# Expert products of a mixture-of-experts layer: from split float32r products to plain 32-bit products of 32 tokens in four column groups

## The chip, the core and the metric

The program runs on one core of one Trainium2 chip. The metric is the device time of one execution in microseconds. A core has five engines with queues of their own: PE multiplies matrices into eight PSUM banks, DVE and ACT work element by element, POOL (GpSimd) here issues the indirect transfers, and SP issues the plain ones. The engines meet only through semaphores.

## The reference, cut to what matters

One trunk layer for 512 latent and 128 context tokens of width 1024: modulation, a mixer of an mLSTM and an S5 branch, and then a mixture of 16 experts of which each picks its own tokens. The last part is:

```python
def ec_moe(h, w_router, b_router, w1, w3, w2):
    B, T, D = h.shape
    cap = CAPACITY_FACTOR * T // N_EXPERTS
    aff = jax.nn.softmax((h @ w_router).astype(jnp.float32) + b_router.astype(jnp.float32), axis=-1)
    topv, topi = lax.top_k(jnp.swapaxes(aff, 1, 2), cap)
    xe = jax.vmap(lambda hb, ib: hb[ib])(h, topi)
    hid = jax.nn.silu(jnp.einsum('becd,edf->becf', xe, w1)) * jnp.einsum('becd,edf->becf', xe, w3)
    ye = jnp.einsum('becf,efd->becd', hid, w2) * topv[..., None].astype(h.dtype)
    return jax.vmap(lambda ib, yb: jnp.zeros((T, D), h.dtype).at[ib.reshape(-1)].add(yb.reshape(-1, D)))(topi, ye)
```

The capacity is 64 latent and 16 context tokens, so each expert multiplies 80 rows by three matrices of 1024 x 1536 float32 values (w1, w3: 1024 to 1536; w2: 1536 to 1024). All of it is float32. The weights of an expert are 18 MiB, those of all 16 are 302 MB.

## The kernel before

The program is a series of blocks. The last ones are the mixer's output products (L1297, with the first expert pieces already being loaded), a routing block (L1395 to L1483: softmax, top-k on DVE, the tokens written row by row to `h2` in DRAM), the expert block (L1486 to L1774), and a final block that reads `moe` back, normalises and writes the result.

**Tiling of the expert block.** An expert is cut into FG = 6 steps of 256 hidden columns. Each step has one piece of 1 MiB of w1, one of w3 and one of w2. The products are made in float32r, a 32-bit format of lower precision that PE streams in one pass: ACT copies the raw piece into `p_h` (`high`, L1692), DVE puts the remainder into `p_l` (`low`, L1737), and PE makes three products for each tile: high by high, high by low, low by high (`up` at L1661, 256 columns each, and `down` at L1634, 512 columns each). The 80 tokens are the stationary operand, the weights stream. The hidden tile of 80 x 256 is turned (L1644), split and then used by `down` one step later, which collects into banks 2 and 3 over the six steps.

**Order of the work.** Every engine's order is written by hand. PE's `step` is: w1 products, transposes of the hidden tile of the step before, w3 products, `down` of the step before. The x rows of the next expert are turned by `begin` (L1619) at the fourth step of the expert at work. The loop `Fori` over pairs of experts repeats one code. At step 1 of the next expert DVE's `take_y` (L1746, L1747) multiplies the two banks by the gate values and raises `y_ready`.

**Queues.** SP loads pieces (`load_piece`, L1232) into nine raw buffers in `place`; each load waits until DVE has split what lay there. POOL's queue alternates: `gather(e+2)` reads the 80 rows of expert e+2 from `h2` (L1587), `scatter(e)` adds the 80 rows of y to `moe` in DRAM (L1598). Gather waits until the x buffer has been turned (`x_turned`), scatter for `y_ready` and for the scatter before it:

```python
for e in range(E):
    if e + 2 < E:
        gather(e + 2)
    scatter(e)
```

## Time and profile before

| | us |
|---|---|
| median of 3 runs | 2079.59 |
| lowest and highest | 2067.19, 2079.82 |
| profiled execution | 2081.2 |
| its span | 2079.2 |

| engine | busy us | share |
|---|---|---|
| PE matmul | 1841.1 | 89% |
| PE weight load | 1409.1 | 68% |
| DVE | 1268.1 | 61% |
| ACT | 939.3 | 45% |
| POOL | 229.7 | 11% |

Busy times are of one profiled execution. The page also cuts the span into 40 slices of 52 us: a digit is the busy share in tenths, PEclk the clock that PE was granted, DMA the mean busy share of the 16 transfer engines. Matmul ends are modelled, so a row of matmuls is read by the distance of the starts rather than by its busy share. "Idle before, releaser" names what ended the wait ahead of an instruction, so far as the semaphores show it.

### The profile page before, as it was taken

What the parts mean: (1) busy time and instruction counts of PE and PEld (TensorE: products, weight loads), DVE (VectorE), ACT (ScalarE), POOL (GpSimd) and SP (SyncE); (2) the same over time, 40 slices, a digit from 0 to 9 for tenths busy, and PEclk for the clock granted to TensorE, in tenths of its full rate; (3) what the DMA queues carried; (4) which work ended last, traced back from release to release, by engine and by line L of the source; (5) the groups of instructions that cost most, each with busy time, mean ns of one, the idle gap of its engine ahead of it and who ended that gap; (6) DMA issues with size and microseconds to landing.
All of it is one profiled execution on the core that took longest, in us unless ns stands there. A gap on an engine that the chain in (4) does not pass through costs nothing. (4 is left out here: it accounts for less than half of the span.)

```text
span 2079.2 us, 26422 instructions
## 1 busy us (share of the span) xinstructions
PE 1841.1 (89%) x10520; PEld 1409.1 (68%) x10520; DVE 1268.1 (61%) x1649; ACT 939.3 (45%) x1207; POOL 229.7 (11%) x130
## 2 busy tenths in 40 slices
PE   7784586999898997799998399999999999999993
PEld 2353344456454554799997298888888888888882
DVE  4487963012112124255554688888888888888873
ACT  2341222121221213444443467777777777777761
POOL 2661620000000000000000101111111111111000
PEclk9886788999899897799999699999999999999997
DMA  9022135110202021111130399999999999999953
GB/s 371 25 68 91 51 96 173 67 41 1 101 0 91 11 81 51 42 72 71 61 125 19 142 342 376 379 380 378 374 375 378 372 379 377 375 378 375 367 194 108
DMA packets 66698, 403.15 MB, mean 194 GB/s; under 512 B 12084, under 2 KB 18740, under 8 KB 25284
## 3 DMA queue, kind: packets, MB, share of 16 engines
q1 hardware_dynamic: 61476, 384.36, 48.8%
q0 software_dynamic: 5152, 17.84, 3.1%
q8 instruction: 47, 0.77, 0.1%
q14 instruction: 23, 0.19, 0.0%
HBM read 383.47 MB, written 16.56 MB: 192 GB/s over the span
## 5 line engine op out<-in xcount | busy, mean ns | idle before, releaser
L1737 DVE TENSOR_TENSOR p_l<-place,p_h 128x2048 fp32r<-128x2048 f32 x288 | 650.4, 2286 | 97.5 <-ACT p_h L1692 97.5
L1692 ACT ACTIVATE p_h<-place 128x2048 fp32r<-128x2048 f32 x288 | 540.3, 1911 | 26.0 <-PEq L1391 20.9
L1661 PE MATMUL bank<-p_h,x_h 128*80 128x256 f32 x1536 | 433.8, 282 | 1.8 <-DVE x_l L1729 1.8
L1661 PE MATMUL bank<-p_l,x_h 128*80 128x256 f32 x1536 | 429.5, 280 | 0.0
L1661 PE MATMUL bank<-p_h,x_l 128*80 128x256 f32 x1536 | 427.7, 278 | 0.0
L1661 PEld LDWEIGHTS bank<-p_h,x_h 128*80 128x80 f32 x1536 | 227.6, 148 | 9.4 <-DVE x_l L1729 2.0
L1661 PEld LDWEIGHTS bank<-p_l,x_h 128*80 128x80 f32 x1536 | 227.9, 148 | 6.0
L1661 PEld LDWEIGHTS bank<-p_h,x_l 128*80 128x80 f32 x1536 | 227.8, 148 | 0.0
L1297 PE MATMUL bank<-a_h,w_h 128*128 128x320 f32 x576 | 184.3, 320 | 19.7 <-DVE w_l L1378 11.0
L1297 PE MATMUL bank<-a_l,w_h 128*128 128x320 f32 x576 | 181.4, 315 | 0.0
L1297 PE MATMUL bank<-a_h,w_l 128*128 128x320 f32 x576 | 181.1, 314 | 0.0
L1634 PE MATMUL bank<-p_h,hid_h 128*80 128x512 f32 x384 | 150.6, 392 | 1.9 <-DVE hid_l L1759 1.9
L1634 PE MATMUL bank<-p_h,hid_l 128*80 128x512 f32 x384 | 151.7, 395 | 0.0
L1634 PE MATMUL bank<-p_l,hid_h 128*80 128x512 f32 x384 | 150.3, 391 | 0.0
L988 PE MATMUL bank<-place,hT 128*128 128x512 f32 x320 | 138.0, 592 | 0.0
L1705 ACT ACTIVATE hid_h<-bank 128x160 fp32r<-128x160 f32 x96 | 29.2, 304 | 240.6 <-PE bank L1644 240.6
L1297 PEld LDWEIGHTS bank<-a_h,w_h 128*128 128x128 f32 x576 | 111.0, 193 | 26.4 <-DVE w_l L1378 12.7
L973 PE MATMUL bank<-hT,place 128*128 128x512 f32 x256 | 112.3, 600 | 2.2 <-PEq L854 2.2
L1297 PEld LDWEIGHTS bank<-a_l,w_h 128*128 128x128 f32 x576 | 111.4, 193 | 0.0
L988 PEld LDWEIGHTS bank<-place,hT 128*128 128x128 f32 x320 | 60.7, 190 | 74.8 <-issue 74.6
L1297 PEld LDWEIGHTS bank<-a_h,w_l 128*128 128x128 f32 x576 | 111.2, 193 | 0.0
L190 PE MATMUL bank<-place,cs 128*2 128x512 f32 x192 | 91.5, 633 | 10.9 <-DMA consts<-consts_dram 10.2
(338 smaller groups left out, 2400.3 us busy)
## 6 DMA issues: line engine op xcount, KB each, us to landing
place<-w_e_dram SPq DMA_DIRECT2D x288, 1024.0 KB, 7.6
place<-w_ada_dram SPq DMA_DIRECT2D x12, 2048.0 KB, 7.9
place<-w_qk_dram SPq DMA_DIRECT2D x4, 2048.0 KB, 7.9
place<-w_vo_dram SPq DMA_DIRECT2D x4, 2048.0 KB, 11.2
place<-w_gate_dram SPq DMA_DIRECT2D x4, 2048.0 KB, 7.5
place<-w_pAB_dram SPq DMA_DIRECT2D x4, 1536.0 KB, 6.5
place<-w_out_dram SPq DMA_DIRECT2D x2, 2048.0 KB, 7.7
xT<-xT_dram SPq DMA_DIRECT2D x1, 2560.0 KB, 18.3
```

Of the source, the lines that this page charges most:

```text
L190: mm = pe.matmul(PS[bank][0:2, :], cs[:, k, :], wslot(ada_at(c))[:, k, :], start=(k == 0), stop=(k == 7))
L973: mm = pe.matmul(PS[u % 2][:, :], w, hT[:, k, 0:LAT], start=(k == 0), stop=(k == 7))
L988: mm = pe.matmul(PS[u % 2][:, :], hT[:, k, t * P:(t + 1) * P], wslot(c)[:, k, :], start=(k == 0), stop=(k == 7))
L1297: mm = pe.matmul(PS[bank][:, 0:TH], wp[:, n % RING, j * P:(j + 1) * P], ap[:, n % RING, x * TH:(x + 1) * TH], start=(k == 0 and i == 0), s ...
L1634: mm = pe.matmul(PS[2 + x][0:CAP, :], (hid_h, hid_l)[a][:, q % 2, t * CAP:(t + 1) * CAP], w2p[b][:, t, x * 512:(x + 1) * 512], start=(q == ...
L1661: mm = pe.matmul(PS[q % 2][0:CAP, at:at + HF], (x_h, x_l)[a][:, u, k, :], wp[b][:, k, :], start=(k == 0 and j == 0), stop=(k == 7 and j == 2))
L1692: act.activation(parts(o, q, name)[0], raw(q, name), ACT.Copy).then_inc(sem(f"{name}_high"), 1)
L1705: act.activation(hid_h[:, q % 2, :], PS[6 + q % 2][:, 0:HC], ACT.Copy).then_inc(sem("hid_high"), 1)
L1737: dve.tensor_tensor(l, raw(q, name), h.bitcast(F32), ALU.subtract).then_inc(sem(f"{name}_split"), 1)
```

## The change

The expert block is written anew, in code without a loop.

- **Products.** x, the weights and the hidden tile stay plain float32 and are not split. PE's 128 columns are used as NG = 4 groups of TJ = 32. The 80 tokens become NJ = 3 sets of 32 (x is padded with zeros from 80 to 128). For each set, four successive matmuls write partitions 0, 32, 64 and 96 on: group g multiplies the same 32 tokens by columns 384 g to 384 g + 383 of w1 or w3, or columns 256 g on of w2.
- **Pieces.** Each matrix is cut into 4 pieces of 1.5 MiB, and a ring of NR = 10 holds them: five in `place`, five in the new `ring_tail`. Five are loaded in the mixer's last steps, the routing block starts with three more and issues two once `h2` is written. From the eleventh on SP waits for `piece_used`.
- **Order.** w1, w3 of expert e, then `down(e-1)` as a whole. x of e+1 is turned in the middle of w1 of e, the hidden tile of e in the middle of `down(e-1)`, now as 9 transposes of 128 x 128.
- **Output.** y lies in 12 blocks of up to 32 x 256; `take_y` has 12 operations instead of 2, and the gate values are laid out anew for it in `gvr`, by way of `topr`. The flag memset ahead of each scatter is gone.

The diff, cut to its core:

```diff
-FG = 6
 NRAW = 3
-FT = FF // P // FG
+NG, TJ, NJ = 4, 32, 3
+FC = FF // NG
+NR, PIECE, AHEAD_MOE = 10, 3072, 10
...
-        PLACE = {"w1": (2, 7, 4), "w3": (3, 8, 0), "w2": (6, 5, 1)}
-        def load_piece(sp, name, e, q):
...
+        moe_pieces = []
+        for e in range(E + 1):
+            for name in ("w1", "w3"):
+                moe_pieces += [(name, e, c) for c in range(4) if e < E]
+            moe_pieces += [("w2", e - 1, c) for c in range(4) if e]
+        piece_at = {x: n for n, x in enumerate(moe_pieces)}
+        flat = place[:].rearrange("p x n -> p (x n)")
+        SLOTS = (4096, 12288, 15360, 8192, 0)
+        ring_tail = []
+        def ring(n):
+            s = n % NR
+            if s < len(SLOTS):
+                return flat[:, SLOTS[s]:SLOTS[s] + PIECE]
+            return ring_tail[0][:, s - len(SLOTS), :]
+        def load_piece(sp, n):
+            name, e, c = moe_pieces[n]
+            sp.dma_start(ring(n), ar["w_e" + name[1]][e, c]).then_inc(sem(f"piece_in{n % NR}"), 16)
...
                 sp.wait_ge(sem("parts_ready"), ends["B3"])
...
+                for n in range(3):
+                    load_piece(sp, n)
                 sp.wait_ge(sem("parts_ready"), ends["O0"])
-                load_piece(sp, "w2", 0, 1)
+                load_piece(sp, 3)
+                sp.wait_ge(sem("parts_ready"), ends["O1"])
+                load_piece(sp, 4)
...
         moe = ctx.enter_context(ExitStack())
-        gval = sb("gval", [CAP, E], F32, moe)
+        gvr = sb("gvr", [P, NJ, E], F32, moe)
         gidx = sb("gidx", [CAP, E], I32, moe)
+        ring_tail.append(sb("ring_tail", [P, NR - len(SLOTS), PIECE], F32, moe))
...
+                for n in range(5, 8):
+                    load_piece(sp, n)
                 sp.wait_ge(sem("h2_out"), 16 * NT)
-                load_piece(sp, "w1", 0, 2)
-                load_piece(sp, "w3", 0, 2)
-                load_piece(sp, "w2", 0, 2)
+                for n in range(8, AHEAD_MOE):
+                    load_piece(sp, n)
...
+                for j in range(NJ):
+                    pe.transpose(PS[7][:, E * j:E * j + E], topr[:, j].rearrange("e g t -> e (g t)"), ident[0:E, 0:E])
+                pe.transpose(PS[7][0:CAP, NJ * E:NJ * E + E], topf[:], ident[0:E, 0:E]).then_inc(sem("top_turned"), 1)
...
+                v(dve.memset(topr[:], 0.0))
                 v(dve.tensor_copy(topf[:], topi[:]))
+                for j in range(NJ):
+                    n = min(TJ, CAP - TJ * j)
+                    dve.tensor_copy(topr[:, j, :, 0:n], bc(topv[:, TJ * j:TJ * j + n].unsqueeze(1), [E, NG, n]))
                 dve.tensor_scalar(topf[:, CAPL:CAP], topf[:, CAPL:CAP], float(LAT), None,
                                   ALU.add).then_inc(sem("top_ready"), 1)
...
+                dve.tensor_copy(gvr[:].rearrange("p j e -> p (j e)"), PS[7][:, 0:NJ * E])
+                dve.tensor_copy(gidx[:], PS[7][0:CAP, NJ * E:NJ * E + E])
...
+            x = sb("x", [P, 2, KD, TJ * NG], F32, st)
+            sl = sq[:].rearrange("p a b -> p (a b)")[:, 0:NJ * FC].rearrange("p (j f) -> p j f", j=NJ)
+            hid = sb("hid", [P, NJ, FC], F32, st)
+            hidT = sb("hidT", [P, 2, NJ, FC], F32, st)
...
-                def pieces(e, q):
...
+                for n in range(AHEAD_MOE, len(moe_pieces)):
+                    sp.wait_ge(sem("piece_used"), n - NR + 1)
+                    load_piece(sp, n)
...
-                    pool.memset(flag[:], 0.0).then_inc(sem("ys_free"), 1)
-                    pool.wait_ge(sem("ys_free"), e + 1)
                     pool.indirect_dma_start(out=ar["moe"][:, :],
                                             out_offset=bass.IndirectOffsetOnAxis(ap=gidx[:, e:e + 1], axis=0),
                                             in_=ys[:, e % 2, :], in_offset=None, compute_op=ALU.add
                                             ).then_inc(sem(f"y_out{e % 2}"), 16)
+                pool.memset(x[:, :, :, CAP:TJ * NG], 0.0).then_inc(sem("x_padded"), 1)
                 gather(0)
...
-            PARTS = ((0, 0), (0, 1), (1, 0))
             @block.tensor
             def _(pe):
-                def begin(i, u):
-                    pe.wait_ge(sem(f"xe_in{u}"), 16 * i + 16)
+                def turn_x(e):
+                    pe.wait_ge(sem(f"xe_in{e % 2}"), 16 * (e // 2 + 1))
+                    if e >= 3:
+                        pe.wait_ge(sem("y_ready"), e - 2)
                     for k in range(KD):
-                        mm = pe.transpose(PS[4 + k // 4][:, (k % 4) * CAP:(k % 4 + 1) * CAP],
-                                          xe[:, u, k * P:(k + 1) * P], ident[0:CAP, 0:CAP])
+                        mm = pe.transpose(PS[6 + k // 4][:, (k % 4) * CAP:(k % 4 + 1) * CAP],
+                                          xe[:, e % 2, k * P:(k + 1) * P], ident[0:CAP, 0:CAP])
                     mm.then_inc(sem("x_turned"), 1)
...
+                def have_piece(n):
+                    pe.wait_ge(sem(f"piece_in{n % NR}"), 16 * (n // NR + 1))
+                def up(name, e, bank):
+                    for c in range(4):
+                        n = piece_at[name, e, c]
+                        have_piece(n)
+                        w = ring(n)[:, 0:2 * FF].rearrange("p (k f) -> p k f", k=2)
+                        for k in range(2):
+                            for j in range(NJ):
+                                for g in range(NG):
+                                    mm = pe.matmul(PS[bank + j][TJ * g:TJ * g + TJ, 0:FC],
+                                                   x[:, e % 2, 2 * c + k, TJ * j:TJ * j + TJ],
+                                                   w[:, k, FC * g:FC * g + FC], start=(c == 0 and k == 0),
+                                                   stop=(c == 3 and k == 1))
+                        mm.then_inc(sem("piece_used"), 1)
+                        if name == "w1" and c == 1 and e + 1 < E:
+                            turn_x(e + 1)
+                    return mm
+                def turn_hid(e):
+                    pe.wait_ge(sem("hid_ready"), e + 1)
+                    for j in range(NJ):
+                        for b in range(3):
+                            mm = pe.transpose(PS[j][:, b * P:b * P + P], hid[:, j, b * P:b * P + P], ident)
                     mm.then_inc(sem("hid_turned"), 1)
...
+                def down(e):
+                    pe.wait_ge(sem("hidT_ready"), e + 1)
+                    if e:
+                        pe.wait_ge(sem("y_ready"), e)
+                    if e + 2 < E:
+                        pe.wait_ge(sem("x_ready"), e + 3)
+                    for c in range(4):
+                        n = piece_at["w2", e, c]
+                        have_piece(n)
+                        w = ring(n)[:, 0:3 * D].rearrange("p (t d) -> p t d", t=3)
+                        for b in range(3):
+                            for j in range(NJ):
+                                for g in range(NG):
+                                    mm = pe.matmul(PS[6 + j // 2][TJ * g:TJ * g + TJ, 256 * (j % 2):256 * (j % 2) + 256],
+                                                   hidT[:, e % 2, j, b * P + TJ * c:b * P + TJ * c + TJ],
+                                                   w[:, b, 256 * g:256 * g + 256],
+                                                   start=(c == 0 and b == 0 and j != 1), stop=(c == 3 and b == 2),
+                                                   skip_group_check=True)
+                        mm.then_inc(sem("piece_used"), 1)
+                        if c == 1 and e + 1 < E:
+                            turn_hid(e + 1)
+                turn_x(0)
+                for e in range(E):
+                    pe.wait_ge(sem("x_ready"), e + 1)
+                    if e:
+                        pe.wait_ge(sem("hidT_ready"), e)
+                    up("w1", e, 0)
+                    if e:
+                        pe.wait_ge(sem("hid_ready"), e)
+                    up("w3", e, 3)
+                    if e:
+                        down(e - 1)
+                    else:
+                        turn_hid(0)
+                down(E - 1)
             @block.scalar
             def _(act):
...
+                def take_x(e):
+                    act.wait_ge(sem("x_turned"), e + 1)
+                    if e == 0:
+                        act.wait_ge(sem("x_padded"), 1)
+                    if e >= 2:
+                        act.wait_ge(sem("piece_used"), piece_at["w3", e - 2, 3] + 1)
+                    for y in range(2):
+                        ins = act.activation(x[:, e % 2, 4 * y:4 * y + 4, 0:CAP],
+                                             PS[6 + y][:, 0:4 * CAP].rearrange("p (k c) -> p k c", k=4), ACT.Copy)
+                    ins.then_inc(sem("x_ready"), 1)
+                take_x(0)
+                for e in range(E):
+                    if e + 1 < E:
+                        take_x(e + 1)
+                    act.wait_ge(sem("piece_used"), piece_at["w1", e, 3] + 1)
+                    if e:
+                        act.wait_ge(sem("hid_ready"), e)
+                    for j in range(NJ):
+                        ins = act.activation(sl[:, j, :], PS[j][:, 0:FC], ACT.Silu)
+                    ins.then_inc(sem("silu_ready"), 1)
+                    act.wait_ge(sem("hid_turned"), e + 1)
+                    if e >= 2:
+                        act.wait_ge(sem("piece_used"), piece_at["w2", e - 2, 3] + 1)
+                    for j in range(NJ):
+                        ins = act.activation(hidT[:, e % 2, j, :], PS[j][:, 0:FC], ACT.Copy)
+                    ins.then_inc(sem("hidT_ready"), 1)
             @block.vector
             def _(dve):
...
+                def take_y(e):
+                    dve.wait_ge(sem("piece_used"), piece_at["w2", e, 3] + 1)
+                    if e >= 2:
+                        dve.wait_ge(sem(f"y_out{e % 2}"), 16 * (e // 2))
+                    for j in range(NJ):
+                        n = min(TJ, CAP - TJ * j)
+                        for g in range(NG):
+                            ins = dve.tensor_scalar(ys[TJ * j:TJ * j + n, e % 2, 256 * g:256 * g + 256],
+                                                    PS[6 + j // 2][TJ * g:TJ * g + n, 256 * (j % 2):256 * (j % 2) + 256],
+                                                    gvr[TJ * g:TJ * g + n, j, e:e + 1], None, ALU.mult)
+                    ins.then_inc(sem("y_ready"), 1)
+                for e in range(E):
+                    dve.wait_ge(sem("silu_ready"), e + 1)
+                    dve.wait_ge(sem("piece_used"), piece_at["w3", e, 3] + 1)
+                    if e:
+                        dve.wait_ge(sem("hid_turned"), e)
+                    for j in range(NJ):
+                        ins = dve.tensor_tensor(hid[:, j, :], sl[:, j, :], PS[3 + j][:, 0:FC], ALU.mult)
+                    ins.then_inc(sem("hid_ready"), 1)
+                    if e:
+                        take_y(e - 1)
+                take_y(E - 1)
         moe.close()
...
     arrays["w_out"] = np.stack([_rows_of(w_out[:, c:c + 512]) for c in range(0, D, 512)])
     arrays["w_glu"] = _rows_of(i["w_glu"][0])
     arrays["w_router"] = _rows_of(i["w_router"][0])
-    for n in ("w_e1", "w_e3"):
-        arrays[n] = i[n][0].reshape(E, KD, P, FG, FT * P).transpose(0, 3, 2, 1, 4).reshape(E, FG, P, KD * FT * P)
-    arrays["w_e2"] = i["w_e2"][0].reshape(E, FG, FT, P, D).transpose(0, 1, 3, 2, 4).reshape(E, FG, P, FT * D)
+    for n, k, w in (("w_e1", 2, FF), ("w_e3", 2, FF), ("w_e2", 3, D)):
+        arrays[n] = i[n][0].reshape(E, 4, k, P, w).transpose(0, 1, 3, 2, 4).reshape(E, 4, P, k * w)
     arrays = {k: np.ascontiguousarray(a) for k, a in arrays.items()}
     nc = bacc.Bacc("TRN2", target_bir_lowering=False, num_devices=1)
```

**Where the order moves.** Two places matter. First POOL's queue in the expert block (hT holds x and y rows, h_dram is `h2`). Before:

```order
L1587 DMA hT<-h_dram,gidx 80x1024 x2
L1587 DMA hT<-h_dram,gidx 80x1024 [waits x_turned]
L1596 MEMSET flag 1x1 [waits y_ready]
L1598 DMA moe_dram<-hT,gidx 640x1024 [waits ys_free]
L1587 DMA hT<-h_dram,gidx 80x1024 [waits x_turned]
```

And now:

```order
L1543 MEMSET x 128x16x48
L1530 DMA hT<-h_dram,gidx 80x1024 x2
L1530 DMA hT<-h_dram,gidx 80x1024 [waits x_turned]
L1538 DMA moe_dram<-hT,gidx 640x1024 [waits y_ready]
L1530 DMA hT<-h_dram,gidx 80x1024 [waits x_turned]
```

The order of gathers and scatters is the same; a memset of x's padding comes first and the flag is gone. The last row shown is the gather of expert 3 in both.

Second PE's queue. Before, at the head of the loop, the x transposes of expert 2i stand between the third and the fourth step of expert 2i - 1, three steps behind the last `down` of expert 2i - 2:

```order
L1634 MATMUL bank<-p_h,hid_l 80x512
L1549 UNCONDITIONAL_BRANCH
L1549 ISA
L1619 MATMUL bank<-consts,hT 128x80 [waits xe_in0]
L1619 MATMUL bank<-consts,hT 128x80 x7
L1654 ISA
L1657 REGISTER_ALU [waits hid_ready]
L1661 MATMUL bank<-p_h,x_h 80x256 [waits w1_split]
```

Now, the second half of `down(0)`, then w1 of expert 2 with the x transposes of expert 3 inside it:

```order
L1590 MATMUL bank<-consts,hid 128x128 [waits hid_ready]
L1590 MATMUL bank<-consts,hid 128x128 x8
L1606 MATMUL bank<-ring_tail,hidT 32x256 [waits piece_in8]
L1606 MATMUL bank<-ring_tail,hidT 32x256 x35
L1606 MATMUL bank<-ring_tail,hidT 32x256 [waits piece_in9]
L1606 MATMUL bank<-ring_tail,hidT 32x256 x35
L1576 MATMUL bank<-place,x 32x384 [waits piece_in0,hidT_ready,x_ready]
L1576 MATMUL bank<-place,x 32x384 x23
L1576 MATMUL bank<-place,x 32x384 [waits piece_in1]
L1576 MATMUL bank<-place,x 32x384 x23
L1561 MATMUL bank<-consts,hT 128x80 [waits y_ready,xe_in1]
L1561 MATMUL bank<-consts,hT 128x80 x7
```

The x transposes of expert 3 now stand two pieces behind the end of `down(0)`, and wait for the gather that POOL issues after the scatter of expert 0.

## Rows read from the trace of the kernel before

**Rows 1.** The page: span, busy parts, and slices of 52 us.

```profile
span 2079.2 us, 26422 instructions
...
PE   7784586999898997799998399999999999999993
...
DMA  9022135110202021111130399999999999999953
GB/s 371 25 68 91 51 96 173 67 41 1 101 0 91 11 81 51 42 72 71 61 125 19 142 342 376 379 380 378 374 375 378 372 379 377 375 378 375 367 194 108
```

**Rows 2.** Timeline (start, us, engine, line): first x transposes and last expert matmul.

```profile
1191.21 1.33 PE L1619 MATMUL bank<-consts,hT 80*128 80x80 f32 x8 [5.12 <-DMA hT<-h_dram,gidx]
...
2028.14 0.40 PE L1634 MATMUL bank<-p_h,hid_l 128*80 128x512 f32 x1
```

**Rows 3.** Busy time by stretch (columns above), near the start and in steady state.

```profile
core 0: us, PE busy (x) PEld busy (x) DVE busy (x) ACT busy (x) POOL busy (x), PEclk, DMA share, GB/s
30.00:40.00 10.00, 10.00 (x30) 5.48 (x30) 3.11 (x6) 5.58 (x8) 6.07 (x6) 0.83 1.03 430
1430.00:1481.60 51.60, 51.54 (x379) 45.32 (x378) 45.20 (x35) 36.63 (x32) 5.42 (x3) 1.00 1.00 378
```

**Rows 4.** Timeline of PE inside one step.

```profile
1500.00 0.28 PE L1661 MATMUL bank<-p_h,x_h 128*80 128x256 f32 x1
...
1501.63 0.28 PE L1661 MATMUL bank<-p_h,x_l 128*80 128x256 f32 x1
1501.75 0.39 PE L1634 MATMUL bank<-p_h,hid_h 128*80 128x512 f32 x1
...
1504.29 0.39 PE L1634 MATMUL bank<-p_h,hid_l 128*80 128x512 f32 x1
```

**Rows 5.** Timeline of POOL from the first scatter on.

```profile
1256.08 0.09 POOL L1596 MEMSET flag<- 1x1 f32 x1 [62.20 <-DVE hT L1747]
1256.45 3.46 POOL L1598 DMA_INDIRECT moe_dram<-hT,gidx  x1 [0.29 <-POOL flag L1596]
1260.22 1.87 POOL L1587 DMA_INDIRECT hT<-h_dram,gidx  x1 [0.30 <-issue]
1308.01 0.09 POOL L1596 MEMSET flag<- 1x1 f32 x1 [45.92 <-DVE hT L1747]
...
1359.94 0.09 POOL L1596 MEMSET flag<- 1x1 f32 x1 [45.93 <-DVE hT L1747]
```

**Rows 6.** Waits of SP's queue from 1300 to 1900 us (total, times, longest).

```profile
SPq L1232 <- DVE p_l L1737: 496.0, 208, 4.4
```

**Rows 7.** Costliest groups (count, busy us, mean ns, idle before).

```profile
L1737 DVE TENSOR_TENSOR p_l<-place,p_h 128x2048 fp32r<-128x2048 f32 x288 | 650.4, 2286 | 97.5 <-ACT p_h L1692 97.5
L1692 ACT ACTIVATE p_h<-place 128x2048 fp32r<-128x2048 f32 x288 | 540.3, 1911 | 26.0 <-PEq L1391 20.9
```

**Rows 8.** PE with plain 32-bit operands: one group of the page, four timeline rows.

```profile
L988 PE MATMUL bank<-place,hT 128*128 128x512 f32 x320 | 138.0, 592 | 0.0
...
421.90 4.46 PE L988 MATMUL bank<-place,hT 128*128 128x512 f32 x10
...
19.98 2.31 PE L190 MATMUL bank<-place,cs 128*2 128x512 f32 x5
...
112.82 1.89 PE L536 MATMUL bank<-consts,place 4*128 4x4 f32 x28
...
1159.02 1.97 PE L1429 MATMUL bank<-consts,hT 128*128 128x128 f32 x16
```

**Rows 9.** DVE and POOL by line: products, last copies of y, a memset.

```profile
L1755 DVE TENSOR_TENSOR hT<-hT,bank 80x256 f32<-80x256 f32 x96 | 39.3, 409 | 2.3 <-ACT hT L1700 2.3
...
2028.58 0.75 DVE L1746 TENSOR_SCALAR hT<-bank,gval 80x512 f32<-80x512 f32 x1 [3.10 <-PE bank L1634]
2029.24 0.74 DVE L1747 TENSOR_SCALAR hT<-bank,gval 80x512 f32<-80x512 f32 x1
...
L306 POOL MEMSET zero<- 128x1024 f32 x1 | 1.0, 955 | 0.0
```

**Rows 10.** Gather (L1587) and scatter (L1598) by line: issue, ns, and landing, us.

```profile
L1587 POOL DMA_INDIRECT hT<-h_dram,gidx x16: 975/1908/3032, 1187.4 to 1883.4; - x16
...
DMA to landing us min/median/max: 3.8/11.6/12.3
...
L1598 POOL DMA_INDIRECT moe_dram<-hT,gidx x16: 1417/3419/3464, 1256.5 to 2030.4; - x16
```

**Rows 11.** Stretches around PE's restart at 1191 us; the seventh value is PEclk.

```profile
1191.00:1193.00 2.00, 1.33 (x8) 1.09 (x8) 2.00 (x1) 0.42 (x2) 0.87 (x2) 0.50 0.51 106
1195.00:1197.00 2.00, 2.00 (x12) 2.00 (x11) 1.83 (x1) 0.14 (x1) 0.00 (x0) 0.50 1.06 309
1199.00:1201.00 2.00, 2.00 (x19) 2.00 (x18) 0.00 (x0) 1.88 (x1) 0.00 (x0) 1.00 1.04 283
```

203 lines of the change are left out of this document (2 added, 201 removed).

## The prediction

> **What bounds the kernel now.** I read the page by slices first: from slice 23 to 37 of 40 PE and DMA both stand at 9 and the rate at 367 to 380 GB/s [rows 1]. That is the expert stage, some 837 us of 2079: its first transpose starts at 1191.21 and its last matmul ends at 2028.14 + 0.40 = 2028.54 [rows 2]. Only this stage is rewritten. Three resources look full there: PE 99.9% busy, DMA share 1.00 at 378 GB/s, DVE 88% [rows 3]. A busy PE row proves little by itself, so I went to the starts. Fifteen matmuls of 256 columns start from 1500.00 to 1501.63, 0.116 us apart, and the twelve of 512 columns behind them from 1501.75 to 1504.29, 0.231 apart, with no gap between the two kinds [rows 4]. An expert has 288 of the first and 72 of the second: 33.4 + 16.6 = 50.0 us, plus 20 transposes of 0.067, 1.3: 51.3 (eight of them start 0.133 apart at half clock, (1.33 - 0.4) / 7 [rows 2]). One expert takes 1308.01 - 1256.08 = 51.93 us, and the next 51.93 again [rows 5]. So PE's pace is the expert's pace. Nobody waits for a weight transfer; it is SP that waits, 496 of 600 us, for buffers that DVE's splitting frees [rows 6]. The transfers are close behind all the same: an expert's 18 MiB (18.87 MB) at the 430 GB/s that the load at 30 to 40 us reached is 43.9 us, at 378 GB/s 49.9 [rows 3].
>
> **Removed.** The splitting of 18 pieces per expert, 1.91 us each on ACT and 2.29 on DVE [rows 7]. It lies beside PE, which waits for neither, so by itself it gives back nothing; it is the cover that other DVE work is judged against, and that work now has DVE nearly to itself. The flag memset (0.09 us) goes too.
>
> **Added on PE: the products.** Per expert 2 x 96 matmuls of 384 columns and 144 of 256 columns, all plain 32-bit, each with 32 stationary columns. A plain 32-bit matmul shows as two passes. Ten such passes of 512 columns take 4.46 us of which the last lasts 0.592 alone, so they start (4.46 - 0.592) / 9 = 0.430 us apart [rows 8]; 384 columns are then 0.322 and 256 columns 0.215 us. How far the four column groups run side by side is the open number. No row has two groups in use, so I bound it: not at all, 384 x 0.322 + 288 x 0.215 = 185.6 us an expert; all four at once, 30.9 + 15.5 = 46.4. Code order puts four matmuls with different groups in succession, which share neither result nor stationary columns, and I take four at once, the end to which the code's order is nearest. One row speaks for less: every plain 32-bit matmul stands as two passes (320 records for 160 calls), the second right behind the first [rows 8], so the second pass of one group is queued ahead of the first pass of the next. By the Trainium skill (PSUM — Partial Sum Buffer, "Engine vs sequencer instructions") matmuls "start and complete in program order". If that holds between groups, only two run at once and the total is that of rival B; no row here has two groups to test it.
>
> There is one floor: pairs of weight load and matmul that have next to nothing to stream (4 columns) still start (1.89 - 0.2) / 27 = 0.063 us apart [rows 8]. 0.322 / 4 = 0.081 stands above this, 0.215 / 4 = 0.054 does not, so the down product is 288 x 0.063 = 18.1, not 15.5. Transposes: x 8 of 80 columns at 0.067, 0.5; hidden 9 of 128 columns, at (1.97 - 0.27) / 15 = 0.113 each 1.0 [rows 8]. Changing four times between 32-column and full-width work: between nothing and one 0.23 us transpose each, say 0.9 together. **Sum on PE 51.4 us, bounds 48.0 and 52.** That alone is no gain over 51.9, and still above the transfers.
>
> **Moved: the gather.** This is the term that decides. GpSimd's queue keeps the order gather(e+2), scatter(e) [rows 5], but the products are now skewed by a whole expert: down(e) runs after the up products of e+1. Gather(e+3) stands behind scatter(e), scatter(e) waits for y(e), and y(e) is complete only after down(e). PE then starts w1(e+2), and after two of its pieces stands at turn_x(e+3), which wants that gather. Before, the same gather had almost a whole expert to land. Count from T, the end of down(e). PE reaches turn_x at T + 30.9 / 4 = T + 7.7. DVE first copies y in 12 operations of 256 columns (before 2 of 512): 0.41 each, the mean of its 80x256 products, 4.9 us [rows 9]. Scatter to gather issue on GpSimd: 1260.22 - 1256.45 = 3.8 [rows 5]. The gather lands 3.8 to 12.3 us after issue, median 11.6 beside full queues [rows 10]. So the rows are there at T + 12.5 to T + 20.3, and with the shortest scatter issue (1.42 instead of 3.4) at T + 10.5. **PE stands still for 2.8 to 12.6 us.** With PE stopped no buffer is freed and the queues drain, so I take a landing of 8 us: 9.0. In 13 of 16 experts, since gathers 0 to 2 are early. After an idle stretch PE starts at half clock: granted 0.50 (the 1.2 GHz level) from 1191 to past 1197, 1.00 after 1199 [rows 11]. That is seven us at half speed, 3.5 lost, after 20 us of rest; after nine I take 2.5, bounds 0 and 3.5.
>
> **Small things.** The ring starts with ten 1.5 MiB pieces, which covers the first expert. Turn_hid(0) waits for three DVE products, 2 us, once. At the end y takes 4.9 us instead of 1.4 [rows 9]: +3.5. Ahead of gather(0) stands a memset of 768 columns (0.955 x 0.75 = 0.7 [rows 9]), and DVE has four more little operations before top_ready: +1.5 together. The 3 copies of the hidden tile on ACT, its 3 products on DVE and the 12 copies of y hide under half a down product, 9 us, or under w1. If it did not, turn_hid would be late next.
>
> **Sum.** 16 x 51.4 + 13 x 11.5 + 2.5 (first x) + 2 = 976.4 against 837.3: +139. With 5: **2081.2 + 144 = 2225 us.** The profiled execution took 2081.2, its span plus 2.0, and lies 1.6 over the median of 2079.59 and 1.4 over the highest run. The forecast's own range: 16 x 50 + 13 x 2.8 + 5 gives about 2090, 16 x 52 + 13 x 16.1 + 5 about 2295.
>
> **Rival B: two groups at once, not four.** Each matmul's two passes stand next to each other in the queue and use the same group, so the second must wait until the first has streamed. If a start cannot overtake a waiting one, the next group's first pass begins with this second pass: one matmul per pass time. Then 192 x 0.322 + 144 x 0.215 = 92.8, + 2.4 = 95.2 an expert. PE reaches turn_x at T + 15.5, the gather is mostly there, and no stall is left. 2081.2 + 16 x 95.2 + 4.5 - 837.3 + 5 = **2777**, and with a weight load of 0.063 exposed in each matmul 3110. For it: the passes in twos [rows 8]. Against it: that a start must wait for the one ahead is seen here only within one group. The rule quoted above leads to this case.
>
> **Rival C: no overlap.** 185.6 + 2.4 = 188 an expert: 2081.2 + 3008 + 4.5 - 837.3 + 5 = **4261**. For it: five passes with only 2 stationary columns take 2.31 us, (2.31 - 0.59) / 4 = 0.43 apart, just like those with 128 [rows 8]; but that is one group alone.
>
> **Rival D, the other side: faster.** Four groups at once with the down product at 15.5, and the gather there in time. The place is turn_x; it decides at a stall of 51.9 - 48.0 = 3.9 us. With a y copy of half the length (2.4), a scatter issue of 1.4 and a landing of 3.8 the rows come at T + 7.9. Then the transfers or PE set 48 to 50: 2081.2 + 16 x 49 + 4.5 - 837.3 + 5 = **2037**. Against: every one of three numbers must be the shortest seen, or shorter. Between D and the forecast lies a stall of 3 to 4 us, which is the old time, 2065 to 2095.
>
> **Chances.** Forecast 0.48, its low end that equals the old time 0.08, D 0.07, B 0.31 (half of it below 2870), C and worse 0.06. The measurement tells about 1% (21 us) from no change. Faster by over 1%: 0.07. Within 1%: 0.08. Slower: 0.85. The range 2065 to 2870 holds the forecast, the even case, and the lower half of B: 0.48 + 0.08 + 0.02 + 0.2.
>
> **What will show it.** Passes of the up product: starts 0.08 us apart is the forecast, 0.16 B, 0.32 C. In the down product 0.063, or 0.054 if the floor was wrong. PE idle before the x transposes, released by the gather's DMA, 9 us thirteen times, with the granted clock falling to half after it. SP should wait for piece_used and PE for no piece. The transfers' rate should fall to 18.87 MB + 0.7 in 63 us, about 310 GB/s. The forecast is wrong if PE waits on piece_in, if pass starts are even and wider than 0.1 us, or if the gather lands within 5 us of issue.

## The result and the profile after

The changed kernel takes 2218.86 us, median of 4 runs (2217.16 to 2228.78), beside 2078.24 us (2067.19 to 2079.82, 4 runs) of the kernel before on the same chip. The ratio is 1.069, 95% interval 1.065 to 1.074: slower. The profiled execution is the highest of the four, 2228.78 us, span 2227.0. Of all executions reported below one was slow, 2088.5 us of the last kernel at a granted clock of 0.887 where its others have 0.93, and its ratio leaves that one out.

From the page of the changed kernel: the span, PE's and DVE's share, four of the slice rows (55.7 us a slice), and three groups. They are to be read beside [rows 1, 7].

```profile
span 2227.0 us, 34174 instructions
...
PE 1819.0 (82%) x15466; PEld 1046.4 (47%) x15466; DVE 651.1 (29%) x1349; ACT 406.0 (18%) x823; POOL 184.1 (8%) x115
...
PE   7866577999999977999975977777898777777982
...
PEclk9877887999898978999997988899998988898996
DMA  8113243102020111112227977888978877788832
GB/s 347 34 52 95 83 125 142 38 0 85 10 85 10 76 48 39 67 67 76 114 97 281 361 297 292 302 319 331 352 309 306 315 294 300 294 316 333 342 125 100
...
L1576 PE MATMUL bank<-place,x 128*32 128x384 f32 x3120 | 270.9, 507 | 0.9 <-ACT x L1639 0.9
...
L1606 PE MATMUL bank<-place,hidT 128*32 128x256 f32 x2304 | 127.9, 379 | 0.0
...
L1561 PE MATMUL bank<-consts,hT 80*128 80x80 f32 x128 | 20.2, 334 | 160.5 <-DMA hT<-h_dram,gidx 160.5
```

In the expert stage nothing is full any more: PE at 7 to 9 tenths, the granted clock at 8 to 9, the rate near 310 GB/s where it was 378. One group carries nearly all the lost time: ahead of the x transposes (L1561) PE stood idle 160.5 us in 14 waits, until the gather's rows had landed. The first wait, 5.6 us, lies ahead of the stage; the other thirteen are 11.2 to 12.7 us long, 11.9 on average. No other line of the stage has more than 6.1.

PE's timeline around one expert (start, us, engine, line, what, count, idle before it):

```profile
1472.96 7.92 PE L1576 MATMUL bank<-ring_tail,x 128*32 128x384 f32 x96
1492.13 1.33 PE L1561 MATMUL bank<-consts,hT 80*128 80x80 f32 x8 [11.24 <-DMA hT<-h_dram,gidx]
1493.39 9.09 PE L1576 MATMUL bank<-ring_tail,x 128*32 128x384 f32 x96
1502.30 15.65 PE L1576 MATMUL bank<-place,x 128*32 128x384 f32 x192
1517.78 4.06 PE L1606 MATMUL bank<-place,hidT 128*32 128x256 f32 x72
1521.66 4.06 PE L1606 MATMUL bank<-ring_tail,hidT 128*32 128x256 f32 x72
```

The 192 passes of w3 start over 1517.78 - 1502.30 = 15.48 us, 0.0806 us each; 72 passes of the down product over 3.88, 0.0539 each. That is a quarter of 0.322 and of 0.215: four column groups at work in both. The same expert's y copy on DVE and its scatter and gather on POOL:

```profile
1473.22 5.92 DVE L1670 TENSOR_SCALAR hT<-bank,gvr 32x256 f32<-32x256 f32 x12 [15.26 <-PE bank L1606]
```

```profile
1479.42 1.44 POOL L1538 DMA_INDIRECT moe_dram<-hT,gidx  x1 [60.02 <-DVE hT L1670]
1481.16 0.91 POOL L1530 DMA_INDIRECT hT<-h_dram,gidx  x1 [0.30 <-issue]
1541.03 1.44 POOL L1538 DMA_INDIRECT moe_dram<-hT,gidx  x1 [58.96 <-DVE hT L1670]
```

The chain of the prediction stands here link by link. Down ends at T = 1472.96, y is copied, the scatter is issued at T + 6.5, the gather at T + 8.2, and its rows are used at T + 19.2. PE had got there at T + 7.9. All gathers (L1530) from issue to landing:

```profile
DMA to landing us min/median/max: 4.1/11.5/12.4
```

Stretches from PE's stop to its restart (us, busy time and count of PE, PEld, DVE, ACT, POOL, then PEclk, DMA share, GB/s):

```profile
1482.00:1484.00 2.00, 0.00 (x0) 0.00 (x0) 0.00 (x0) 0.00 (x0) 0.07 (x1) 1.00 0.97 369
...
1488.00:1490.00 2.00, 0.00 (x0) 0.00 (x0) 0.00 (x0) 0.00 (x0) 0.00 (x0) 0.50 1.00 336
1490.00:1492.00 2.00, 0.00 (x0) 0.00 (x0) 0.00 (x0) 0.00 (x0) 0.00 (x0) 0.50 0.35 117
1492.00:1494.00 2.00, 1.87 (x12) 1.29 (x16) 0.00 (x0) 0.51 (x2) 0.00 (x0) 0.50 0.00 0
...
1496.00:1498.00 2.00, 2.00 (x32) 0.72 (x24) 0.00 (x0) 0.00 (x0) 0.00 (x0) 1.00 0.00 0
```

PE stopped at 1472.96 + 7.92 = 1480.88. The queues go on at full share to 1490 and run dry near 1491, because no buffer is freed any more. The gather's rows are there only then. Afterwards no transfer runs at all for a while, and PE's granted clock is at its lower level, 0.50.

### The profile page after: what moved, and what is told of

Same layout as the page of the kernel before. It is cut to its first block and busy times, and to the rows that moved or that the text cites. A ratio compares the mean times of both kernels' runs of the same rounds, so it can differ in the third digit from the quotient of the medians.

```text
span 2227.0 us, 34174 instructions
## 1 busy us (share of the span) xinstructions
PE 1819.0 (82%) x15466; PEld 1046.4 (47%) x15466; DVE 651.1 (29%) x1349; ACT 406.0 (18%) x823; POOL 184.1 (8%) x115
## 5 line engine op out<-in xcount | busy, mean ns | idle before, releaser
L1576 PE MATMUL bank<-place,x 128*32 128x384 f32 x3120 | 270.9, 507 | 0.9 <-ACT x L1639 0.9
L1576 PE MATMUL bank<-ring_tail,x 128*32 128x384 f32 x3024 | 257.9, 501 | 1.4 <-issue 1.4
L1681 DVE TENSOR_TENSOR hid<-sq,bank 128x384 f32<-128x384 f32 x48 | 23.7, 549 | 623.8 <-issue 546.6
L1311 PE MATMUL bank<-a_h,w_h 128*128 128x320 f32 x576 | 183.9, 319 | 20.2 <-DVE w_l L1392 11.5
L1576 PEld LDWEIGHTS bank<-place,x 128*32 128x32 f32 x3120 | 99.7, 114 | 161.6 <-issue 158.8
L1576 PEld LDWEIGHTS bank<-ring_tail,x 128*32 128x32 f32 x3024 | 95.6, 113 | 156.3 <-issue 155.5
L1670 DVE TENSOR_SCALAR hT<-bank,gvr 32x256 f32<-32x256 f32 (+1 forms) x192 | 92.2, 480 | 249.5 <-PE bank L1606 246.9
L1561 PE MATMUL bank<-consts,hT 80*128 80x80 f32 x128 | 20.2, 334 | 160.5 <-DMA hT<-h_dram,gidx 160.5
L1606 PE MATMUL bank<-ring_tail,hidT 128*32 128x256 f32 x2304 | 129.9, 384 | 6.1 <-issue 6.1
L1606 PE MATMUL bank<-place,hidT 128*32 128x256 f32 x2304 | 127.9, 379 | 0.0
L1606 PEld LDWEIGHTS bank<-ring_tail,hidT 128*32 128x32 f32 x2304 | 73.0, 111 | 60.2 <-issue 12.0
L1606 PEld LDWEIGHTS bank<-place,hidT 128*32 128x32 f32 x2304 | 71.7, 110 | 53.6 <-issue 5.1
L1561 PEld LDWEIGHTS bank<-consts,hT 80*128 80x128 f32 x128 | 16.5, 213 | 170.9 <-DMA hT<-h_dram,gidx 169.6
```

The source lines that it names most:

```text
L1311: mm = pe.matmul(PS[bank][:, 0:TH], wp[:, n % RING, j * P:(j + 1) * P], ap[:, n % RING, x * TH:(x + 1) * TH], start=(k == 0 and i == 0), s ...
L1561: mm = pe.transpose(PS[6 + k // 4][:, (k % 4) * CAP:(k % 4 + 1) * CAP], xe[:, e % 2, k * P:(k + 1) * P], ident[0:CAP, 0:CAP])
L1576: mm = pe.matmul(PS[bank + j][TJ * g:TJ * g + TJ, 0:FC], x[:, e % 2, 2 * c + k, TJ * j:TJ * j + TJ], w[:, k, FC * g:FC * g + FC], start=(c ...
L1606: mm = pe.matmul(PS[6 + j // 2][TJ * g:TJ * g + TJ, 256 * (j % 2):256 * (j % 2) + 256], hidT[:, e % 2, j, b * P + TJ * c:b * P + TJ * c + TJ],
L1670: ins = dve.tensor_scalar(ys[TJ * j:TJ * j + n, e % 2, 256 * g:256 * g + 256], PS[6 + j // 2][TJ * g:TJ * g + n, 256 * (j % 2):256 * (j % ...
L1681: ins = dve.tensor_tensor(hid[:, j, :], sl[:, j, :], PS[3 + j][:, 0:FC], ALU.mult)
```

## Experiments

**Gather ahead.** The gather goes one place forward, past the scatter.

```diff
                 gather(1)
+                gather(2)
                 for e in range(E):
-                    if e + 2 < E:
-                        gather(e + 2)
+                    if e + 3 < E:
+                        gather(e + 3)
```

> The changed kernel with POOL's queue reordered: the gather of expert e+3 stands ahead of the scatter of expert e, not behind it. Theory (PE stands still only because the gather is issued behind the scatter): no PE idle ahead of the x transposes, granted clock 1.00 through the stage, 160 us of waiting and some 14 x 1.8 us of half clock gone; PE's own 48.3 us per expert would give 2219 - 185 = 2034 us. If the weight transfers then hold the pace at 378 GB/s (50.5 us per expert), 2069. Rival (the gather only hides another wait, e.g. the copies of y or missing pieces): PE idles elsewhere by as much and the time stays above 2150.

Measured: 2035.59 us (2030.55 to 2041.79), ratio 0.982, interval 0.978 to 0.986. The theory's 2034 holds: the stall was more than the whole loss. PE's timeline, POOL's, and one stretch of 600 us:

```profile
1418.44 7.92 PE L1577 MATMUL bank<-ring_tail,x 128*32 128x384 f32 x96
1426.30 0.77 PE L1562 MATMUL bank<-consts,hT 80*128 80x80 f32 x8
1427.00 7.95 PE L1577 MATMUL bank<-ring_tail,x 128*32 128x384 f32 x96
...
1958.60 9.99 PE L1607 MATMUL bank<-ring_tail,hidT 128*32 128x256 f32 x144 [6.09 <-issue]
```

```profile
1376.29 1.43 POOL L1538 DMA_INDIRECT moe_dram<-hT,gidx  x1 [45.95 <-DVE hT L1671]
...
1424.90 1.44 POOL L1538 DMA_INDIRECT moe_dram<-hT,gidx  x1 [45.97 <-DVE hT L1671]
```

```profile
1300.00:1900.00 600.00, 600.00 (x8541) 287.83 (x8537) 88.41 (x183) 40.55 (x99) 27.27 (x23) 1.00 1.01 404
```

An expert takes 1424.90 - 1376.29 = 48.61 us, PE is never idle, its clock is full, and the transfers run at 404 GB/s.

**The consumer later.** Instead of the gather earlier, the x transposes are issued half an up product later.

```diff
-                        if name == "w1" and c == 1 and e + 1 < E:
+                        if name == "w3" and c == 1 and e + 1 < E:
```

> The changed kernel with POOL's order kept, but the x transposes of the next expert moved from behind two pieces of w1 to behind two pieces of w3. Theory: PE gets there 23.3 us after the end of the down product, the gather lands 19.2 us after it, so nothing is waited for and the time is that of the kernel with the gather ahead, 2034 to 2069. Rival (the gather lands when the loads in flight are through, so its landing moves with PE's pace): some 3 to 8 us of waiting are left per expert, 2080 to 2150.

Measured: 2033.17 us (2032.02 to 2042.29), ratio 0.982 (0.978 to 0.986). The same as the gather ahead: either end of the wait can be moved.

**The y copy halved.** ACT takes groups 2 and 3 of y, DVE groups 0 and 1.

```diff
+                def take_y(e):
...
+                        for g in range(NG // 2, NG):
+                            ins = act.activation(ys[TJ * j:TJ * j + n, e % 2, 256 * g:256 * g + 256],
...
-                        for g in range(NG):
+                        for g in range(NG // 2):
                             ins = dve.tensor_scalar(
```

> The changed kernel with half of the 12 copies of y moved to ACT (groups 2 and 3), POOL's order kept. Theory (the stall is a chain of copies, scatter issue, gather issue and landing, less 7.75 us): y is ready 2.9 us earlier, so the stall falls from 11.4 to 8.5 us and the time by 14 x 2.9 = 41 us to 2178. Rival (the gather lands only when the weight loads ahead of it are through): the landing takes as much longer as the issue is earlier, 2219.

Measured: 2195.23 us (2192.52 to 2202.3), ratio 1.058 (1.054 to 1.063): 23.6 us less than the changed kernel, where the theory said 41 and its rival nothing. DVE's part, the next x transposes, and the gathers' landing:

```profile
1458.90 2.92 DVE L1689 TENSOR_SCALAR hT<-bank,gvr 32x256 f32<-32x256 f32 x6 [15.26 <-PE bank L1609]
```

```profile
1477.08 1.33 PE L1563 MATMUL bank<-consts,hT 80*128 80x80 f32 x8 [10.51 <-DMA hT<-h_dram,gidx]
```

```profile
DMA to landing us min/median/max: 3.9/12.7/13.3
```

The copy is 3.0 us shorter, but the landing grows from 11.5 to 12.7, and the sum of the stalls falls only from 160.5 to 143.0. The other 6 us of the gain fit the end, where y is on the path twice ("Once only" in the account below): the wait ahead of the last down product is 3.19 us instead of 6.09, and behind that product the kernel takes 52.6 us instead of 55.5. So the landing is no fixed delay: issued earlier, the gather lands later after its issue. That it then meets more loads still ahead of it is the likely reason.

**No loads.** In two kernels only the first ten pieces are loaded and 182 of 192 loads are left out, so the products run on stale weights: once with the gather ahead, once with the gather where the change has it.

```diff
-                for n in range(AHEAD_MOE, len(moe_pieces)):
-                    sp.wait_ge(sem("piece_used"), n - NR + 1)
-                    load_piece(sp, n)
+                sp.wait_ge(sem("piece_used"), len(moe_pieces))
...
-                    pe.wait_ge(sem(f"piece_in{n % NR}"), 16 * (n // NR + 1))
+                    pe.wait_ge(sem(f"piece_in{n % NR}"), 16)
```

> The kernel with the gather ahead of the scatter, and only the first ten weight pieces loaded; all later products use what lies in the ring. Left out: 182 of the 192 loads. It measures PE's own pace. Theory: 31.0 + 15.5 + 1.7 = 48.2 to 48.5 us per expert, 2034 us. Against the run with loads this tells how much the transfers cost: if that one is at 2034 too, nothing; if it is at 2069, 2.2 us per expert.

> The changed kernel as it is (scatter ahead of the gather), with only the first ten weight pieces loaded. It takes the weight loads from beside the gather. Theory: the gather lands in 4.1 us, the shortest seen, instead of 11.5, PE waits 5.9 + 0.6 + 1.8 + 4.1 - 7.75 = 4.6 us per expert, time 2100 to 2115. Rival (landing is a property of the gather, whatever runs beside it): 11 us as now, 2219.

Measured: 2033.95 us with the gather ahead, one run, against 2035.59 with all loads. At 404 GB/s the transfers cost nothing; PE alone sets 48.6 us. With the gather in its place 2128.82, one run, above the expected 2100 to 2115. Its x transposes, the passes behind them, and the landing:

```profile
1449.57 1.33 PE L1559 MATMUL bank<-consts,hT 80*128 80x80 f32 x8 [5.23 <-DMA hT<-h_dram,gidx]
1450.83 10.42 PE L1574 MATMUL bank<-ring_tail,x 128*32 128x384 f32 x96
```

```profile
DMA to landing us min/median/max: 4.0/4.9/5.3
```

On queues without weight loads a gather lands in 4.9 us. The other 6.6 of the 11.5 are the weight loads. My expectation had the stall too small, 4.6 us where the thirteen are 5.3 on average, and left out most of the clock: here the 96 passes take 10.42 us instead of 7.92. That is one restart of thirteen, and they differ. Against undisturbed rows of as many passes, the passes behind a stall of 5.1 to 5.5 us took 1.2 to 2.6 us longer, 1.8 on average; in the changed kernel, behind 11.2 to 12.7 us, 1.0 to 2.6, 1.7 on average. A stall half as long cost as much clock.

**The groups in another order.** Four kernels change nothing but the loops around the products. Per k the changed kernel goes through the groups fastest (0 1 2 3, for three token tiles). "In turn" finishes a group first, 3 matmuls or 6 passes in a row. "Two groups" lets 0 and 1 alternate for six matmuls, then 2 and 3. "Group by piece" and "pairs by piece" do the same over a whole piece: 12 passes in a row in one group (18 in the down product), or 24 (36) in a pair.

```diff
-                            for j in range(NJ):
-                                for g in range(NG):
+                            for g in range(NG):
+                                for j in range(NJ):
```

> The changed kernel with the two inner loops of the products swapped: three matmuls in column group 0, then three in group 1, and so on. Same matmuls, same number. Theory (only neighbours in the queue run side by side): passes start one by one 0.32 us apart inside a group, 150 to 186 us of products per expert, time 3800 to 4260. Rival (each group has a queue of its own, deep enough for six passes, or starts overtake freely): the pace stays near 0.08 us per pass and the time near 2219.

> The changed kernel with the order of matmuls such that only two column groups alternate for six matmuls, then the other two. Theory (as many passes run at once as neighbours in the queue have different groups): passes start in twos 0.32 us apart, 93 us of products per expert, no wait for the gather, time about 2790. Rival (the hardware overlaps whatever is queued): near 2219.

Measured: in turn 2454.51 us, two groups 2242.91, one run each. Program order of starts (4260 and 2790) fell in both. In the two-groups kernel a pass of 384 columns took 0.081 us as in the changed kernel, here 236 of them in (19.58 - 0.49) / 235:

```profile
1231.21 19.58 PE L1576 MATMUL bank<-place,x 128*32 128x384 f32 x236
```

But "order makes no difference" fell too, with the groups in turn: 232 passes of that kernel's up product start over 26.49 - 0.49 = 26.0 us, 0.113 each, 2.8 groups at work. Its weight loads on PE (PEld), then those of the changed kernel, where they come in fours:

```profile
1410.15 0.17 PEld L1576 LDWEIGHTS bank<-ring_tail,x 128*32 128x32 f32 x4 [0.18 <-issue]
1410.50 0.14 PEld L1576 LDWEIGHTS bank<-ring_tail,x 128*32 128x32 f32 x2 [0.18 <-issue]
1410.83 0.17 PEld L1576 LDWEIGHTS bank<-ring_tail,x 128*32 128x32 f32 x4 [0.18 <-issue]
```

```profile
1199.24 0.12 PEld L1576 LDWEIGHTS bank<-place,x 128*32 128x32 f32 x4 [0.20 <-issue]
1199.56 0.12 PEld L1576 LDWEIGHTS bank<-place,x 128*32 128x32 f32 x4 [0.20 <-issue]
```

Each row begins one pass time (0.322) after the last. In turn there are 4 and 2, then again 4 and 2: six passes in two pass times.

> All products of one column group over a whole piece, then the next group: 12 passes in a row in one group in w1 and w3, 18 in w2 (6 in the kernel with groups in turn). Theory, a limited reach: TensorE starts a pass as soon as its group is free, past passes that still wait, but looks only some 8 to 12 passes ahead. With groups in turn 6 passes in a row gave 2.8 groups at work; with 12 it would be 1.7 to 2.0 groups (0.322 / 1.85 = 0.17 us per pass of 384 columns), with 18 about 1.4 to 2.0 (0.12 per pass of 256). Per expert 384 x 0.17 + 288 x 0.12 + 2.2 = 102, no stall at turn_x (PE comes there 17 us after the end of down): 2034 + 16 x (102 - 48.6) = 2890 us, range 2750 to 3150. Rival, each group has its own long queue: 12 in a row lose little more than 6 did, 2450 to 2500 us. Rival, starts in program order: one group at work, 4260 us.

Measured: 3444.56 us, one run. No number of mine held: neither the reach of 8 to 12 passes (2750 to 3150), nor a long queue per group, nor program order. The pattern of the loads shows how it ran:

```profile
1739.97 0.14 PEld L1576 LDWEIGHTS bank<-ring_tail,x 128*32 128x32 f32 x2 [0.18 <-issue]
1740.32 0.11 PEld L1576 LDWEIGHTS bank<-ring_tail,x 128*32 128x32 f32 x1 [0.21 <-issue]
...
1741.61 0.11 PEld L1576 LDWEIGHTS bank<-ring_tail,x 128*32 128x32 f32 x1 [0.21 <-issue]
1741.94 0.14 PEld L1576 LDWEIGHTS bank<-ring_tail,x 128*32 128x32 f32 x3 [0.21 <-issue]
1742.26 0.14 PEld L1576 LDWEIGHTS bank<-ring_tail,x 128*32 128x32 f32 x2 [0.18 <-issue]
1742.58 0.14 PEld L1576 LDWEIGHTS bank<-ring_tail,x 128*32 128x32 f32 x2 [0.18 <-issue]
```

From 1739.97 to 1742.58 there are 12 passes (2, five times 1, 3, 2) in 2.61 us, 8.1 pass times: 12 in a row cost 8, and 6 in a row cost 2. The next group can start when about four passes of the one before are left. The two-groups kernel, with 6 passes for each of two groups, fits that too. From this I formed the theory of the last experiment, a waiting place of four passes for each group.

> Groups 0 and 1 alternate for a whole piece (24 passes in w1 and w3, 36 in w2), then groups 2 and 3. Theory, formed from the three orders before: passes leave the program in order into a waiting place of their group, which holds four (the running one included), and only when that place is full does the next pass, of whatever group, have to wait. So n passes in a row in one group cost n - 4 pass times: 2 for 6 (seen 2.1), 8 for 12 (seen 8.1), 14 for 18 (seen 14.6). With pairs 12 + 12 passes cost 12 - 4 = 8 pass times instead of 12, three groups at work: 24 x 0.322 / 8 ... that is 0.108 us per pass of 384 columns; 18 + 18 cost 14, 2.57 groups, 0.084 per pass of 256. An expert 384 x 0.108 + 288 x 0.084 + 2.2 = 67.9 us plus a stall at turn_x of about 6 as with the groups in turn: about 2450 us, range 2400 to 2500. Rival, one common reach of four passes for all groups: 2.35 and 2.2 groups, 0.137 and 0.098, 83 us an expert and a stall of 3: about 2625 us. Rival, a pair is enough for full overlap as with six in a row: 2240 us.

Measured: 2487.45 us, one run, inside the theory's 2400 to 2500; the common reach (2625) and the pair that is enough (2240) fall.

```profile
1415.57 25.66 PE L1576 MATMUL bank<-ring_tail,x 128*32 128x384 f32 x228
...
1455.06 12.61 PE L1606 MATMUL bank<-place,hidT 128*32 128x256 f32 x138
```

The up passes start (25.66 - 0.49) / 227 = 0.111 us apart (0.108 expected), the down passes (12.61 - 0.38) / 137 = 0.089 (0.084): 3 and 6% over what was expected by the rule. That the rule is the mechanism is not shown; it describes the four orders.

**The kernel before without its third product.** Its split products are p_h·x_h, p_h·x_l and p_l·x_h; here p_h·x_l is left out, and its like in the down product.

```diff
-            PARTS = ((0, 0), (0, 1), (1, 0))
+            PARTS = ((0, 0), (0, 1))
```

> The kernel before, with the third of the three split products (x or hidden low by weight high) left out, all else as it is. Theory (PE's pace was the expert's pace at 51.9 us): PE needs some 35 us, and the next bound sets in: the transfers at about 50 us or DVE at 47.5 us per expert, so the time falls by 16 x 2 to 16 x 4, to 2015 to 2048. Rival (the transfers were the bound already): 2079 unchanged.

Measured: 1993.79 us (1991.82 to 2000.73), ratio 0.962 (0.958 to 0.966), below my range.

```profile
1300.00:1900.00 600.00, 493.26 (x3293) 385.07 (x3291) 579.57 (x434) 467.13 (x405) 65.41 (x37) 1.00 1.02 409
```

PE is busy 493 of 600 us and the transfers run at 409 GB/s, against 378 in [rows 3]. So 378 was PE's pace handed on to SP and not the queues' limit. An expert takes 47.0 us here (scatters at 1330.16, 1377.28, 1424.09 and 1471.19 us), and DVE is busy 579.57 of the 600, 97%; SP still waits 488 of them for buffers that DVE's splitting frees, and ACT only 15 for transfers. So DVE's pace is the next one, and 409 is not shown to be the queues' limit either. My expectation had DVE right at 47.5 and the transfers too slow at 50.

**The best version.** The gather ahead and the halved y copy together.

> Gather one expert earlier together with half of the y copies on ACT. Without a stall at turn_x the y copy is on the path only once, behind the last down product. There the change of y copies alone showed 2.9 us of copying instead of 5.9 us, so 2035.6 - 3.0 = 2032.6 us, ratio to the kernel before about 0.979 (range 2028 to 2040). PE stays the bound: 48.6 us an expert, no wait from the second expert to the last. Rival: ACT, which now waits for the end of down(e-2) before it takes x(e+1), hands the x tiles or the hidden tile over late; then PE shows idle time ahead of w1 or of the hidden transposes, 0.5 to 2 us an expert, and the time is 2045 to 2068.

Measured: 2029.63 us, median of 4 runs (2027.23 to 2088.5), ratio 0.977, interval 0.974 to 0.981. The theory holds. Of the kernels that leave no product out it has the shortest time, 2.3% under the kernel before; that it also beats the gather ahead alone (2035.59, ratio 0.982) is not shown by the times, for the intervals overlap. The traces show two terms shorter: the last copy by 3.0 us, and the wait ahead of the last down product by 2.9. From the first x transposes to the end the profiled execution is 5.0 us shorter (844.0 instead of 849.0).

```profile
1957.67 9.66 PE L1610 MATMUL bank<-ring_tail,hidT 128*32 128x256 f32 x144 [3.19 <-DVE hT L1690]
```

## Why the prediction was right

The forecast was 2225 us against 2218.86, and its mechanism, the gather behind the scatter, is the right one: without it the kernel gains 43 us instead of losing 141. But the near hit owes much to errors that cancel, and that is luck. The stated range of 2065 to 2870 us also holds an unchanged time, so being inside it says little; the value and the mechanism are what was tested. The expert stage (first x transposes to the end of the last down product) was forecast as 976.4 us; in the trace it is 2171.54 - 1193.65 = 977.9. Its terms, with the kernel with the gather ahead as the measure for PE alone (stage 1182.57 to 1976.36, 793.8 us):

| term | forecast | measured |
|---|---|---|
| 16 experts on PE | 16 x 51.4 = 822.4 | 16 x 48.61 = 777.8 |
| stall at turn_x | 13 x 9.0 = 117.0 | 160.5 - 5.6 = 154.9 |
| clock after the stall | 13 x 2.5 = 32.5 | 977.9 - 793.8 - 154.9 = 29.2 |
| once only | 2.5 + 2 = 4.5 | 793.8 - 777.8 = 16.0 |
| sum | 976.4 | 977.9 |

(The 5.6 us are the first x transposes' wait, which lies ahead of the stage. The clock's 29.2 and the 16.0 are what the other numbers leave, not rows of their own.)

**Removed: right for PE, not for GpSimd.** PE waited next to nothing for the splitting, and its end gave PE no time directly. But GpSimd has issued its indirect transfers in less than half the time since: an expert's scatter took 3.42 us and its gather 1.91 before, 1.44 and 0.91 after the change. The last scatter before shows that the flag memset is not the reason, for it stands ahead of that one too; what is different there is that DVE has nothing left to split.

```profile
1983.51 3.42 POOL L1598 DMA_INDIRECT moe_dram<-hT,gidx  x1 [0.28 <-POOL flag L1596]
2030.04 0.09 POOL L1596 MEMSET flag<- 1x1 f32 x1 [43.11 <-DVE hT L1747]
2030.41 1.42 POOL L1598 DMA_INDIRECT moe_dram<-hT,gidx  x1 [0.28 <-POOL flag L1596]
```

No run takes the splitting away by itself, so that it is DVE's work beside it is likely and not shown.

**Four groups side by side: right.** 0.0806 us per pass, to the digit. What the prediction held against it was that second passes queued ahead would hold the next group back; they do not, as long as few of them wait in a row. Rival B rested on the Trainium skill (PSUM — Partial Sum Buffer, "Engine vs sequencer instructions"), by which matmuls "start and complete in program order". Taken of passes, as the prediction took it, that gives 2777 us for the changed kernel and 2790 for the two-groups kernel, and they take 2218.86 and 2242.91. Taken of whole matmuls it would allow the changed kernel's pace, for four neighbours in four groups can start together; the changed kernel alone doesn't decide that. The other orders do. With starts of whole matmuls in order, 24 passes would need 8 pass times in the two-groups kernel and 16 with the groups in turn, by my estimate from 0.322 us a pass 0.107 and 0.215 us for each; measured are 0.081 and 0.113. So between column groups the runs do not agree with the rule either way; within a group nothing here speaks against it.

**The floor of 0.063 us: wrong.** It came from matmuls of 4 columns in one group [rows 8] and was applied where the four groups overlap. Measured is 0.0539 per pass, so 15.5 us and not 18.1 an expert. The upper value was taken, and the lower was true. With the changeovers also smaller than put (48.61 - 31.0 - 15.5 - 1.8 = 0.3, not 0.9) the PE term was 45 us too high in all.

**The stall: right place, too small.** Of its links the y copy takes 5.92 us, not 4.9: 0.41 was the mean of products of 80x256 in the kernel before, and the copies of 32 partitions go at 0.48 each. The scatter's issue takes 1.44, less than the 3.4 taken, so with two gaps of 0.3 the gather is issued at T + 8.2 and not T + 8.7. The landing was mis-sized: I took 8 us because the queues drain when PE stops, and it was 11.5. They do drain, but only as fast as they can carry what is already queued. The stretches show the queues at full share for 9 of the 11 us of PE's rest; the no-loads kernel shows a landing of 4.9 us without the loads. PE's stop hardly shortens the landing: with the gather ahead, where the transfers never stop, the median is 12.5, and it was 11.6 in the kernel before. So 19.2 - 7.9 = 11.3 us here and 11.9 on average, against 9.0. The stated 2.8 to 12.6 just misses the longest, 12.7; its upper end was worked out with the median landing, not the longest. How the gather's packets share the queues with the loads stays open; that it lands with the drain's end is seen in the changed kernel and in the one with the halved copy.

**The clock: about right.** 29.2 / 13 = 2.2 us per stall, 2.5 forecast. The rows bear it out: the eight transposes take 1.33 us instead of 0.77, and the passes behind them 1.7 longer on average.

**Once only: too small.** The first experts' loss at half clock and hand-overs were counted. Not counted was that the last two down products follow each other with no up product between, so down(15) waits for the copy of y(14): 6.09 us in the trace. The profile puts it down to "issue"; that it is the copy shows in the halved one, where it is 3.19 and the releaser is named.

**Small things.** Behind the last down product the time rose from 2079.2 - 2028.5 = 50.7 to 2227.0 - 2171.5 = 55.5 us, 4.8, where 3.5 was put for y. Ahead of the stage it rose by 2.4 in this run; in the ten kernels made from the changed one, with almost the same code ahead of it, the stage began 7.5 to 16.4 us sooner, so such a difference between two single traces means nothing. The runs bear that out: the profiled one was 10 us above the median of its kernel.

**The chances.** The sum for the range counts 0.2 for the half of B below 2870, where half of 0.31 is 0.155; so it comes to 0.735 and not 0.78.

**Rival D** was described correctly, with 48 to 50 us an expert and 2037 us; its condition, the gather in time, just isn't met by the change. It is met by one line more.

## What to carry to other kernels

When a step is skewed in a software pipeline, list every queue on which something now stands behind it. Here one gather behind one scatter cost more than the whole new inner loop gained, and a profile of the kernel before shows both rows next to each other. A small transfer issued while the ring's loads are queued landed some 12 us after its issue instead of 5, and where PE stood waiting for it, with the end of that queue; so shortening the work ahead of it gained less than the work's length, and issuing it a stage earlier gained all. And a resource that reads full at the bottleneck's pace (378 GB/s) need not be at its limit: 409 was reached, and the limit was not found.

## What the runs showed of the hardware that was not expected

- Plain 32-bit matmuls with 32 stationary columns in four column groups run fully side by side: 0.0806 us per pass of 384 columns and 0.0539 per pass of 256, against 0.322 and 0.215 in one group. Their weight loads are recorded in fours within 0.12 us.
- The order in the code matters for it, but not from one neighbour to the next. With 2, 6 and 12 passes in a row in one group a pass of 384 columns took 0.081, 0.113 and 0.22 us; with 2, 6 and 18 a pass of 256 took 0.054, 0.079 and 0.174. A change of group after each matmul gave full overlap, a change after three matmuls cost 40% more; two in a row were not tried. Two groups that alternate for six matmuls kept full overlap (0.081).
- A gather by index landed in 4.9 us (median) without weight loads. Beside them the medians were 11.5 to 12.9 in most kernels, 9.9 in the kernel before without its third product, 7.6 with the groups in turn and 5.0 with the group by piece, the slowest kernel.
- The issue of a scatter took 3.42 us and that of a gather 1.91 while DVE split weights, 1.42 to 1.44 and 0.91 otherwise; the cause is not shown.
- Behind thirteen rests of 5.1 to 5.5 us the next 48 to 240 passes took 1.8 us longer than undisturbed on average, behind thirteen of 11.2 to 12.7 us 1.7.
